# Another order of merge, output, first pick and last norm, with norm factors spread by rounded products

## The edit

In the list of steps the second turn of `merged` comes ahead of the last up product, the first output chunk is taken in two halves around the third turn, and the low part of the last output chunk is made ahead of the residuals. The third output piece has a bank of its own. Two idle products are added between the first value products. The diagonals of the norm factors are rounded, with a low rest made on VectorE, and the spread multiplies both with rounded ones. The first expert's number is computed directly from the scores in PSUM and their indices, and the copy of the scores follows it. In the last norm the first half is multiplied by its gain on VectorE, then scaled and stored by ScalarE; the second half is made on VectorE and stored as before.

```diff
-IDLE_PRODUCTS = 11
...
-    ("diagonals",), ("value_out", 4), ("lambda", 0), ("value_out", 5), ("lambda", 1), ("split", 3), ("value_out", 6),
+    ("diagonals",), ("value_out", 4), ("lambda", 0), ("value_out", 5), ("lambda", 1), ("diagonals_low",), ("split", 3), ("value_out", 6),
...
-    ("split_high", _O + 2), ("up", 2), ("turn_m", 0), ("merge", 1), ("low_m", 0), ("up", 3), ("turn_m", 1), ("low_m", 1),
-    ("split_low", _O + 2), ("merge", 2), ("merge", 3), ("out", 0, None, 0, 4), ("turn_m", 2), ("low_m", 2), ("turn_m", 3), ("low_m", 3),
-    ("out", 1, None, 0, 2),
-    ("out", 1, None, 2, 4), ("split_high", _O + 3), ("residual", 0), ("residual", 1), ("out", 2, 0, 0, 4),
-    ("split_low", _O + 3), ("turn_x2", 0), ("out", 2, 1, 0, 4), ("turn_x2", 1), ("out", 3, 0, 0, 4), ("residual", 2), ("out", 3, 1, 0, 4),
+    ("split_high", _O + 2), ("up", 2), ("turn_m", 0), ("merge", 1), ("low_m", 0), ("turn_m", 1), ("low_m", 1), ("up", 3),
+    ("split_low", _O + 2), ("merge", 2), ("merge", 3), ("out", 0, None, 0, 2), ("turn_m", 2), ("low_m", 2),
+    ("out", 0, None, 2, 4), ("turn_m", 3), ("low_m", 3), ("out", 1, None, 0, 2),
+    ("out", 1, None, 2, 4), ("split_high", _O + 3), ("split_low", _O + 3), ("residual", 0), ("residual", 1), ("out", 2, 0, 0, 4),
+    ("out", 2, 1, 0, 4), ("turn_x2", 0), ("out", 3, 0, 0, 4), ("turn_x2", 1), ("residual", 2), ("out", 3, 1, 0, 4),
...
+            idle_products(11)
...
+                    if (s, i) == (1, 0):
+                        idle_products(2)
...
                     for b in range(2):
-                        last = nc.tensor.matmul(bank[:, 2 + b, :], ones[:, :],
-                                                rs_diag[:, 4 * b:4 * b + 4, :].rearrange("p s t -> p (s t)"), start=True,
-                                                stop=True)
+                        for part in (rs_diag, rs_diag_low):
+                            last = nc.tensor.matmul(bank[:, 2 + b, :], ones_r[:, :],
+                                                    part[:, 4 * b:4 * b + 4, :].rearrange("p s t -> p (s t)"),
+                                                    start=part is rs_diag, stop=part is rs_diag_low)
...
-                        if part == 1 and late == 0:
-                            eng.wait_ge(S["x1_added"], 2)
-                        last = half_product(bank[:, 1 - part, 0:WC], merged_t, n, late == 0, late == 1,
+                        last = half_product(bank[:, 1 + 2 * part, 0:WC], merged_t, n, late == 0, late == 1,
...
+                elif step == "diagonals_low":
+                    eng.wait_ge(S["ident_in"], 16)
+                    eng.wait_ge(S["rs_diag_made"], 1)
+                    for s in range(SLOTS):
+                        last = nc.vector.scalar_tensor_tensor(out=rs_diag_low[:, s, :], in0=ident, scalar=rs[:, s:s + 1],
+                                                              in1=f32(rs_diag[:, s, :]), op0=ALU.mult, op1=ALU.subtract)
+                    last.then_inc(S["rs_diag_lowered"], 1)
...
+                        eng.wait_ge(S["key_scored"], 1)
+                        for r in range(2):
+                            last = nc.vector.max(top[:, r, 0:8], bank[:, 7, r * NK:(r + 1) * NK])
+                        link(last)
+                        for r in range(2):
+                            last = nc.vector.max_index(top_i[:, r, 0:8], top[:, r, 0:8], bank[:, 7, r * NK:(r + 1) * NK])
+                        link(last)
+                        nc.vector.scalar_tensor_tensor(out=expert[:, 0:1], in0=top_i[:, 0, 0:1], scalar=float(NK),
+                                                       in1=top_i[:, 1, 0:1], op0=ALU.mult,
+                                                       op1=ALU.add).then_inc(S["picked"], 1)
+                        first_picks()
...
+            eng.wait_ge(S["sumsq"], SLOTS + 2)
+            eng.wait_ge(S["half_mean"], 1)
+            nc.scalar.activation(sd[:, 13:14], ss[:, 10:11], ACT.Sqrt, bias=ss[:, 11:12], scale=1.0 / D).then_inc(S["std3"], 1)
+            eng.wait_ge(S["rstd3"], 1)
+            eng.wait_ge(S["final_gained"], 1)
+            copy(y[:, 0:512], y[:, 0:512], "normed_early", rs[:, 13:14])
+            eng.wait_ge(S["normed_early"], 1)
+            eng.dma_start(out_d[:, 0:512], y[:, 0:512]).then_inc(S["stored"], 16)
...
-            eng.wait_ge(S["sumsq"], SLOTS + 2)
-            nc.vector.tensor_tensor(ss[:, 11:12], ss[:, 9:10], ss[:, 10:11], ALU.add).then_inc(S["acc_summed"], 1)
+            eng.wait_ge(S["gain_final_in"], 16)
+            eng.wait_ge(S["sumsq"], SLOTS + 1)
+            nc.vector.tensor_scalar(ss[:, 11:12], ss[:, 9:10], 1.0 / D, EPS, ALU.mult, ALU.add).then_inc(S["half_mean"], 1)
+            nc.vector.tensor_tensor(y[:, 0:512], bank[:, 2, :], gain_final[:, 0:512], ALU.mult).then_inc(S["final_gained"], 1)
             eng.wait_ge(S["std3"], 1)
-            link(nc.vector.reciprocal(rs[:, 13:14], sd[:, 13:14]))
-            eng.wait_ge(S["gain_final_in"], 16)
-            for b in range(2):
-                half = slice(b * 512, (b + 1) * 512)
-                nc.vector.scalar_tensor_tensor(out=y[:, half], in0=bank[:, 2 + b, :], scalar=rs[:, 13:14],
-                                               in1=gain_final[:, half], op0=ALU.mult, op1=ALU.mult).then_inc(S["normed"], 1)
+            nc.vector.reciprocal(rs[:, 13:14], sd[:, 13:14]).then_inc(S["rstd3"], 1)
+            eng.wait_ge(S["rstd3"], 1)
+            nc.vector.scalar_tensor_tensor(out=y[:, 512:D], in0=bank[:, 3, :], scalar=rs[:, 13:14],
+                                           in1=gain_final[:, 512:D], op0=ALU.mult, op1=ALU.mult).then_inc(S["normed"], 1)
```

More of the change, by code:

```diff
@@ L318, in build_program @@
     lam_prod = at("lambda_products", 197, [P, 2, HD])
-    rs_diag = at("rstd_diag", 203, [P, SLOTS, P])
+    rs_diag, rs_diag_low = (at(n, kb, [P, SLOTS, P], F32R) for n, kb in (("rstd_diag", 203), ("rstd_diag_low", 160)))
     ones = at("ones", 175, [P, P])
+    ones_r = at("ones_rounded", 175.5, [P, P], F32R)
     g_mix = at("mix_gain", 207.71875, [P, KT])
@@ L333, in build_program @@
     sem("ident_in", "gain_in", "first_in", "second_in", "small_in", "swa_tab_in", "gate_bias_in", "subkeys_in", "x_own_in", "gain_ffn_in", "diff_tab_in",
-        "gain_final_in", "last_v_in", "stored", "eps_set", "idle_set", "x_gained_late",
+        "gain_final_in", "last_v_in", "stored", "eps_set", "idle_set", "rs_diag_lowered", "x_gained_late",
         "sumsq", "std", "rs_diag_made", "rstd_k_out", "x_hi", "first_hi", "w_hi", "v_out", "q_out", "qT_out", "swa_kv_out", "kT_swa_out", "lam_exp", "swa_exped",
@@ L343, in build_program @@
         "head_squared", "o_ready", "gate_added", "merged", "mT_lo", "x1_added", "x1_summed", "x1_gained", "rstd2", "best_in", "picked",
-        "dotted", "act_weighed", "acc_summed", "normed",
+        "dotted", "act_weighed", "half_mean", "final_gained", "rstd3", "normed", "normed_early",
         "spread", "v_near", "v_sum", "q_sum", "q_turned", "swa_kv_sum", "k_turned", "swa_scored", "swa_turned", "swa_valued", "k_sum", "scored",
@@ L432, in _ @@
             load(NUMBER["W", PH - 1])
-            for b in range(2):
-                half = slice(b * 512, (b + 1) * 512)
-                eng.wait_ge(S["normed"], b + 1)
-                eng.dma_start(out_d[:, half], y[:, half]).then_inc(S["stored"], 16)
+            eng.wait_ge(S["normed"], 1)
+            eng.dma_start(out_d[:, 512:D], y[:, 512:D]).then_inc(S["stored"], 16)
             eng.wait_ge(S["stored"], 32)
@@ L506, in _, with idle_products @@
             eng.wait_ge(S["idle_set"], 1)
-            for _ in range(IDLE_PRODUCTS):
-                nc.tensor.matmul(bank[:, 7, 0:WC], idle[:, 0:P], idle[:, :], start=True, stop=True)
+            def idle_products(n):
+                for _ in range(n):
+                    nc.tensor.matmul(bank[:, 7, 0:WC], idle[:, 0:P], idle[:, :], start=True, stop=True)
+            idle_products(11)
             for step, *a in FRONT + BACK:
@@ L570, in _ @@
                     eng.wait_ge(S["v_out"], 4)
-                    eng.wait_ge(S["ones_set"], 1)
                     eng.wait_ge(S["rs_diag_made"], 1)
+                    eng.wait_ge(S["rs_diag_lowered"], 1)
                     for b in range(2):
-                        last = nc.tensor.matmul(bank[:, 2 + b, :], ones[:, :],
-                                                rs_diag[:, 4 * b:4 * b + 4, :].rearrange("p s t -> p (s t)"), start=True,
-                                                stop=True)
+                        for part in (rs_diag, rs_diag_low):
+                            last = nc.tensor.matmul(bank[:, 2 + b, :], ones_r[:, :],
+                                                    part[:, 4 * b:4 * b + 4, :].rearrange("p s t -> p (s t)"),
+                                                    start=part is rs_diag, stop=part is rs_diag_low)
                     last.then_inc(S["spread"], 1)
@@ L816, in _ @@
                     eng.wait_ge(S["ident_in"], 16)
```

(29 more changed lines are left out.)

## The program it belongs to

```python
xn = rms_norm(x, norm_mix_g)
qa, ka, va, qb, kb, vb, gl = split(xn @ w_in)
gates = sigmoid(gl + gate_bias)
ya = sliding_window_sink_attention(qa, ka, va, sinks) @ w_up_a
yb = differential_attention(qb, kb, vb, ...) @ w_up_b
x = x + (gates[:, :, 0] * ya + gates[:, :, 1] * yb) @ w_out
xn2 = rms_norm(x, norm_ffn_g)
q = (xn2 @ wq)                      # 8 heads, 2 halves of 128
s = einsum('thpd,hpnd->thpn', q, subkeys)
v_top, i_top = top_k(s, 16)         # of 128, for each half
cand = v_top[:, :, 0, :, None] + v_top[:, :, 1, None, :]
cand_idx = i_top[:, :, 0, :, None] * 128 + i_top[:, :, 1, None, :]
best, pos = top_k(cand, 16); experts = take(cand_idx, pos); g = softmax(best)
act = gelu(einsum('td,thkd->thk', xn2, u[experts])) * g
x = x + einsum('thk,thkd->td', act, v[experts])
return rms_norm(x, norm_final_g)
```

## The kernel as it stood

| what | before |
|---|---|
| median of 3 runs | 627.06 us (622.5 to 641.15) |
| the profiled execution's own time | 623.02 us |
| its span, slowest core (all cores) | 621.2 us (615.9 to 621.2) |
| TensorE busy | 500.5 us, 81% |
| VectorE busy | 350.2 us, 56% |
| ScalarE busy | 196.1 us, 32% |
| granted TensorE clock, mean of the cores | 0.900 to 0.914 |
| fetches of expert rows | 134.23 MB of 182.69 MB moved |
| first fetch issued | 208.86 us |
| last fetch issued by the indirect queue | 584.3 us |

### Its profile

One profiled execution on the slowest core, in us unless ns is written; L12 is line 12 of the kernel. 1 busy time (PEld: TensorE's weight loads), 2 busy tenths in 40 slices (PEclk: granted clock), 3 DMA queues, 4 the chain that ended last, 5 costly groups with the idle time before them and its releaser, 6 DMA issues.

```text
span 621.2 us, 5293 instructions; the slowest of 8 cores (615.9 to 621.2 us)
## 1 busy us (share of the span) xinstructions
PE 500.5 (81%) x1752; PEld 297.7 (48%) x1752; DVE 350.2 (56%) x830; ACT 196.1 (32%) x391; POOL 130.1 (21%) x138
## 2 busy tenths in 40 slices
PE   7999999999999996966777587666864767477884
PEld 6887878778847893422323233222321322133331
DVE  5825452669756679755646646645555564434444
ACT  3488642357643332311211131131131121111123
POOL 0400000000000224532224224232333233323300
PEclk8999999999999997987878879788889888987899
DMA  8988712139999499999999999999999999999993
GB/s 223 341 266 264 253 64 106 50 127 332 311 341 349 155 313 340 334 341 342 339 338 331 339 338 346 340 337 330 335 342 339 346 335 338 338 331 351 342 327 152
DMA packets 28683, 182.69 MB, mean 294 GB/s; under 512 B 3568, under 2 KB 4080, under 8 KB 8048
## 3 DMA queue, kind: packets, MB, share of 16 engines
q0 software_dynamic: 18576, 134.23, 63.4%
q1 hardware_dynamic: 10080, 48.12, 23.3%
HBM read 181.81 MB, written 0.52 MB: 294 GB/s over the span
## 4 chain that ended last, share of the span: by engine, by line
DMA 46%; PE 42%; DVE 7%; ACT 3%; issue 2%; SPq 0%; DVEq 0%; POOLq 0%; ACTq 0%
DMA expert_rows<-experts,expert 45%; PE banks L763 12%; PE banks L199 6%; PE banks L200 6%; PE banks L201 6%; PE banks L502 4%; DVE expert_rows L1245 3%; PE banks L683 2%; DVE w_lo L967 1%; PE banks L483 1%; DMA w_raw<-first_weights 1%; PE banks L651 1%; ACT diag L942 1%; PE banks L632 1%; DVE scores_diff L1111 1%
## 5 line engine op out<-in xcount | busy, mean ns | idle before, releaser
L763 PE MATMUL banks<-expert_rows,diag 128*128 128x512 f32 x512 | 272.6, 693 | 106.2 <-ACT diag L942 106.2
L1245 DVE CUSTOM_DVE_ANT_0 expert_rows<-expert_rows,banks 128x1024 f32<-128x1024 f32 x128 | 155.6, 1220 | 162.5 <-DMA expert_rows<-experts,expert 162.3
L763 PEld LDWEIGHTS banks<-expert_rows,diag 128*128 128x128 f32 x512 | 110.7, 222 | 267.5 <-ACT diag L942 134.0
L466 POOL DMA_INDIRECT expert_rows<-experts,expert x127 | 120.7, 950 | 440.4 <-PE banks L763 229.9
L936 ACT ACTIVATE act<-hidden,rstd_sb 128x4 f32<-128x4 f32 (+2 forms) x39 | 11.6, 296 | 231.7 <-DVE hidden L1245 231.7
L942 ACT ACTIVATE diag<-ident_sb,act_w 128x128 f32<-128x128 f32 x128 | 42.0, 391 | 71.8 <-DVE act_w L1250 69.8
L967 DVE TENSOR_TENSOR w_lo<-w_raw,w_hi 128x2048 fp32r<-128x2048 f32 (+2 forms) x23 | 48.8, 2123 | 25.2 <-ACT w_hi L773 25.0
L199 PE MATMUL banks<-w_hi,xT 128*128 128x512 f32 (+1 forms) x127 | 50.5, 397 | 2.3 <-DVE w_lo L967 1.4
L200 PE MATMUL banks<-w_lo,xT 128*128 128x512 f32 (+1 forms) x127 | 49.0, 386 | 0.0
L201 PE MATMUL banks<-w_hi,xT 128*128 128x512 f32 (+1 forms) x127 | 48.9, 385 | 0.0
L773 ACT ACTIVATE w_hi<-w_raw 128x2048 fp32r<-128x2048 f32 (+2 forms) x23 | 40.5, 1760 | 6.8 <-PE banks L201 4.0
(11 more groups left out here) (202 smaller groups left out, 443.9 us busy)
## 6 DMA issues: line engine op xcount, KB each, us to landing
w_raw<-weights SPq DMA_DIRECT2D x32, 1024.0 KB, 10.7
x_raw<-x_rows SPq DMA_DIRECT2D x8, 512.0 KB, 14.2
x_gained<-x_near SPq DMA_DIRECT2D x8, 256.0 KB, 9.7
x_gained<-x_far SPq DMA_DIRECT2D x4, 512.0 KB, 13.6
expert_rows<-experts,expert POOLq DMA_INDIRECT x127, 26.8
gate_bias_sb<-gate_bias SPq DMA_DIRECT2D x1, 1024.0 KB, 6.1
subkeysT<-subkeys SPq DMA_DIRECT2D x1, 1024.0 KB, 12.4
w_raw<-first_weights SPq DMA_DIRECT2D x2, 256.0 KB, 5.4
```

What stands on the lines that cost most here:

```text
L466: eng.indirect_dma_start(rows[j % ROWS][:, :], None, experts, bass.IndirectOffsetOnAxis(expert[:, j:j + 1], 0)).then_inc(row_in[j % ROWS], 16)
L763: last = nc.tensor.matmul(bank[:, 2 + b, :], diag[j % DIAGS][:, :], rows[j % ROWS][:, D + b * 512:D + (b + 1) * 512], start=False, stop=j ...
L1245: nc.vector.tensor_tensor_reduce(out=u, in0=u, in1=x_ps, scale=1.0, scalar=0.0, op0=ALU.mult, op1=ALU.add, accum_out=hidden[:, j:j + 1]).t ...
```

## On the chip

New time over old: 1.0299, so slower.

The changed kernel takes 642.53 us (median of 4 runs, 642.1 to 643.48) against 624.96 us of the kernel before (median of 4, 622.5 to 641.15). The ratio is 1.0299, with a 95% interval of 1.0243 to 1.0356: slower by 3%. It is taken of the fast runs alone, which leaves out the 641.15 us of the kernel before (its cores are not on record) and the 643.48 us of the changed kernel, in which cores 2 and 3 kept a mean clock of 0.91 and were done at 614.3 and 618.3 us, the six others at 637.2 to 641.6 us. The profiled execution took 642.58 us; its cores' spans are 637.6 to 640.8 us against 615.9 to 621.2 us.

The account below looks back on a forecast made before the run. From the first pick on, expert-row transfers were taken to bound the kernel, so gains come from starting them earlier or behind them. Five terms sum to 6 us; from 623.0 us profiled and 627.1 us median: 618.5 us, range 612 to 625.

Parts of the forecast that it names:

- The eight new VectorE operations fall into idle time.: At the spread of the norm factors: the added VectorE operations were taken to cost no time; rounded products save 1 us.
- Idle products against the half clock: At 11 to 16 us: two idle products fill TensorE's pause, saving some 2.7 us or costing about 1; 1 us on average.
- The spread by rounded products: At the spread: four rounded products take 0.9 us instead of 1.88 us in four passes, saving 1 us.
- The order of merge and output: Around the last up product and output chunks: waits of 1.03 and 0.67 us go, second merge freed; about 2.5 us.
- The first pick: Ahead of the first expert fetch: no more waiting for the scores' copy (0.39 us) and two casts, saving 0.7 us.
- The last norm: At the kernel's end: two halves, 1.41 us one behind the other, run side by side and one add goes; 0.9 us.
- The forecast's own way to a slower kernel: Idle products at half clock, early output split delaying residuals over 2 us, transfers no earlier: about 629 us; slower by over 2%, 0.02.

## Looking back

### Why the prediction was wrong

The forecast was 618.5 us in a range of 612 to 625 us, from a sum of five savings of 6 us; the kernel took 642.5 us. The main cause is the clock. The low rests of the norm factors' diagonals come late on VectorE, TensorE idles 2.6 to 3.7 us on each core ahead of the spread, the granted clock falls to half on all eight, and some 5 to 8 us after it is back it goes to 0.81 and stays there until 227 to 229 us. With the low rests made right behind the diagonals, and nothing else altered, the changed kernel took 618.5 us; with the wait kept but filled by products of ones, 620.7 us; with a pause of 4 us put into the kernel before, that one took 648.7 us. The forecast gave a kernel slower by over 2% a chance of 0.02.

**The step that failed.** "The eight new VectorE operations fall into idle time." As to VectorE that is true, but it is not the question, which is when TensorE comes to want them. They were placed behind a chain: lambda products, a table load of ScalarE, an exponential, two small VectorE operations. In the kernel before, on core 4, the diagonals end at 49.69 us, the chain at 52.80 us, and TensorE starts the spread at 54.50 us:

```profile
47.25 2.44 ACT L818 ACTIVATE rstd_diag<-ident_sb,rstd_sb 128x128 f32<-128x128 f32 x8
...
52.65 0.15 DVE L1077 TENSOR_SCALAR lambda_small<-lambda_small 128x1 f32<-128x1 f32 x1
...
54.50 1.88 PE L574 MATMUL banks<-rstd_diag,ones 128*128 128x512 f32 x4
```

These 1.7 us are less than the 2.19 us that the operations take, and six of the eight cores have no more than 1.65 to 2.1 us. Only cores 3 and 7 have over 3 us (3.7 and 3.1), because they had run at half clock for a while before 18 us and TensorE was late on them. The page shows the slowest core, core 3, and its slack was its own. But from this alone the wait would be about 0.6 us (an estimate: 2.19 us, and 0.15 us from their end to the spread's start, less 1.70 us). The larger part the change made itself. ScalarE now rounds the ones ahead of the diagonals, and for the ones it waits 2.56 us for VectorE, on all eight cores. Core 4 of the changed kernel:

```profile
49.51 0.31 ACT L820 ACTIVATE ones_rounded<-ones 128x128 fp32r<-128x128 f32 x1 [2.56 <-DVE ones L1086]
...
49.73 2.44 ACT L822 ACTIVATE rstd_diag<-ident_sb,rstd_sb 128x128 fp32r<-128x128 f32 x8
...
55.12 0.15 DVE L1084 TENSOR_SCALAR lambda_small<-lambda_small 128x1 f32<-128x1 f32 x1
```

The diagonals end at 52.17 us and the chain at 55.27 us, both 2.5 us later than before, while TensorE is through 0.5 us sooner, at 54.0 us. What was 1.7 us of slack is 1.3 us too late, and with the operations behind it the wait is 3.65 us.

**What a pause costs was taken as its length.** The kernel before already showed the clock at half on cores 3 and 7 for 3 to 7 us, on core 3 after pauses of 1.35 and 0.96 us within 3 us. That was read as a local price. The same fall on all cores at once was followed by 0.81 over 150 us of products: on core 6, which paused 2.56 us, the way from the spread to the first fetch took 169.3 us, against 148.2 us with the low rests early. So 21 us are of the clock and 3 us of the later start.

The Trainium skill, page "TensorE: Matmul & The Clock Gate", section "Seeing it yourself", says that a peak-current limiter can take a whole die to 13/16 of the clock once three of its cores run dense matmuls. The value agrees, 0.81. The condition does not by itself: in the profiled execution of the kernel before, TensorE was busy for at least 193 of the 199 us from 16 to 215 us on each of the eight cores, at 1.00 but for the first 2 us on core 3. Nor does the whole die: with the pause put into the kernel before, cores 4 and 5 stayed at 1.00 beside cores 6 and 7 at 0.81.

**The five savings**, by the changed kernel with the low rests early, where the clock does not hide them:

- Idle products against the half clock, 1 us: nothing on the median core. Only cores 3 and 7 had the half clock. Core 3 reached the spread 2.4 us earlier, but the median of the cores is 54.3 us before and 54.6 us now. The two products were taken out only of the kernel that pauses (641.5 us against 642.5 us), so their worth at full clock was not measured by itself. (The term counts 18 products at half clock; the trace has 14, and for these its 2.7 us is about right.)
- The spread by rounded products, 1 us: on core 3 the second product behind it starts 1.14 us after the spread's start instead of 1.95 us. But a new wait of 0.5 to 0.8 us for the next weight chunk's low part stands 3 to 4 us further on, so that at most 0.3 us is left.
- The order of merge and output, 2.5 us: from the turn of the merged rows to the first key scores 20.75 us instead of 24.31 us on core 3, so 3.6 us, more than forecast.
- The first pick, 0.7 us: from those scores to the first fetch 2.40 us instead of 3.19 us, so 0.8 us, as forecast.
- The last norm, 0.9 us: nearly nothing. The two halves are made side by side and the last store is issued 0.9 us sooner after the last square, but both stores now go out at once and land after 2.7 to 2.8 us instead of 2.1 us, so that the end comes 5.2 us after the start of the last square instead of 5.3 us.

These make 4.5 us (3.6, 0.8 and 0.1); measured were 4.0 us (618.49 against 622.52 us), where the forecast's sum was 6 us. The savings were over-sized by 2 us; the pause and the clock, which the sum did not hold, are the other 24 us (642.53 less 618.49). That this kernel's 618.49 us is also the forecast's 618.5 us is luck: 6 us off the two times that it starts from, 623.0 and 627.1 us, gives 617.0 and 621.1 us, and the 4.0 us that were saved came off a lower 622.5 us.

The forecast's own way to a slower kernel, 629 us, had the wrong mechanisms: the idle products ran at full clock on all eight cores, and the early split of the last output chunk, which does hold up the first residual by 1.7 us (its product is done at 189.2 us, VectorE turns to it at 190.9 us, right behind the split), holds up nothing else, as TensorE has other products and does not wait.

The rows behind three of these terms, from core 3 of the changed kernel with the low rests early. The merge and output:

```profile
179.11 0.60 PE L481 MATMUL banks<-ident_sb,merged 128*128 128x128 f32 x4
...
182.58 0.79 PE L198 MATMUL banks<-w_hi,mergedT 128*128 128x512 f32 x1
...
188.70 2.29 DVE L979 TENSOR_TENSOR w_lo<-w_raw,w_hi 128x2048 fp32r<-128x2048 f32 x1 [1.38 <-ACT w_hi L775]
...
190.91 0.42 DVE L1191 TENSOR_TENSOR x_after_mixing<-banks,x_own 128x256 f32<-128x256 f32 x1
```

The turn of both merged parts (179.11) stands ahead of the last up product, and the first output product (182.58) has no wait. VectorE's split of the last chunk (188.70, 2.29 us) ends where the first residual starts. The first pick:

```profile
199.86 0.52 PEld L752 LDWEIGHTS banks<-subkeysT,q2T 128*128 128x128 f32 x4 [0.66 <-ACT q2T L775]
...
201.81 0.16 DVE L1213 SCALAR_TENSOR_TENSOR expert<-top_index 128x1 uint32<-128x1 uint32 x1
...
202.06 0.38 ACT L775 ACTIVATE key_scores<-banks 128x256 f32<-128x256 f32 x1 [2.26 <-DVE expert L1213]
...
202.26 1.11 POOL L464 DMA_INDIRECT expert_rows<-experts,expert  x1 [179.83 <-DVE expert L1213]
```

The maxima are taken straight from the scores' bank, the expert's number is written at 201.81 us and the fetch leaves at 202.26 us, while the copy of the scores comes behind. The last norm:

```profile
610.08 0.60 ACT L957 ACTIVATE squares<-banks 128x512 f32<-128x512 f32 x1
...
611.32 0.72 ACT L775 ACTIVATE y<-y,rstd_sb 128x512 f32<-128x512 f32 x1 [0.23 <-DVE rstd_sb L1284]
611.32 0.75 DVE L1286 SCALAR_TENSOR_TENSOR y<-banks,rstd_sb,gain_final 128x512 f32<-128x512 f32 x1
612.08 0.41 ACTq L966 DMA_DIRECT2D out<-y  x1
612.10 0.35 SPq L434 DMA_DIRECT2D out<-y  x1
```

Both halves start at 611.32 us and take 0.72 and 0.75 us, and both stores are issued at 612.1 us; the span ends at 615.3 us.

### What to carry to other kernels

A wait of TensorE on all cores at the same point is not paid by its length: here 3 us of waiting cost 24 us, as the clock fell and came back lower for the rest of the dense stage. Before an operation is put ahead of a product, compare, core by core, the end of its whole chain with TensorE's arrival, and not only on the slowest core that the page shows; and ask what else of the change makes that chain longer (here ScalarE's 2.56 us for the ones). Where a short wait can't be avoided, fill it: here 15 products without use kept the clock, and the kernel took 620.7 us instead of 642.5 us.

### What the runs showed of the hardware

The granted clock had three values: 1.00 and 0.50 (2.4 and 1.2 GHz), and 0.81. The third is shared between cores, and in pairs. With a pause of 3.9 to 4.2 us on all eight cores of the kernel before, cores 4 and 5 alone stayed at 1.00 and ended at 622 and 626 us, the others at 644 to 646 us; in another execution of that kernel it was cores 0 and 1 (623.8 and 625.9 us). In the changed kernel the two cores of a pair went to 0.81 within a microsecond of each other (each core's time counts from its own start), cores 4 and 5 both at about 68.5 us, though core 5 had been back at 1.00 since 61 us and core 4 only since 63.3 us.

In the changed kernel without the idle products, a core that had hardly paused (0.17 us) and two that had paused 2.3 and 2.6 us went to 0.81 with their neighbours without having fallen to half. So a core's own fall to half is neither needed for its 0.81 nor enough. The 0.81 may also come without a pause, late: one pair fell to it between 170 and 180 us (by the mean clock of the stretches) in the longest of the five executions with the low rests early and in the longest of the eight with the wait filled, and these were some 3 us longer than the others. One execution of the kernel before took 641.15 us, as long as the changed kernel; its cores are not on record, so what it met is not known.

What was shown is that pauses of this length on all cores bring the 0.81 about, on most cores of an execution though not on every one, and that work in their place prevents it there. What it is in the pauses that does so stays open. It may be the return of many cores from half to full clock together: that fits most of the traces with a pause, and that in the kernel before two cores alone fell to half, at 11 to 18 us, without a 0.81 behind it. But it was not tried by itself, it leaves out the pair of cores that both went to 0.81 without having been at half, and the late falls have no cause here.

Two stores of 256 KB issued at the same time from two queues landed after 2.6 to 3.0 us (with the low rests early, all cores); two issued 0.7 us apart from one queue landed after 2.0 to 2.3 us (the kernel before, medians of the two). The Trainium skill, page "DMA: Bandwidth & Descriptors", section "Issuing engines are not separate DMA queues", says that starting DMAs on several engines at once saves only the time to issue them; the trace agrees in that nearly nothing came of it, 5.2 against 5.3 us from the start of the last square to the end.
